# Hybrid attention block: later transposes and norms in TensorE's order, loads ordered by need, casts and memsets on Pool, a second output buffer in the last head

## The diff under test

- The first loads: four pieces of x at once, two more when the fourth has landed; weight block 0 when x piece 1 has landed, block 1 after piece 3, block 2 after piece 4 has landed and the norms are in order. The table of sliding-window biases is issued at the start of the fourth stage instead of after it.
- The statistics and the norms of the next 512 tokens are placed by delays (`later`) all through the stage, one norm at a time.
- The high part's cast goes to Pool until the second sliding-window group is in order, and back to VectorE after that; `T_SS` goes from 3400 to 4300.
- The zeroing of the heads' padded q and k tiles goes to Pool, over all 128 partitions instead of 64.
- In the differential heads the norm, its scaling and its transposes are placed later (2600, 700 and 1500 become 4000, 1200 and 3500), and the scaling is two products over 128 x 512 instead of four operations over 128 x 128.
- Head 7 accumulates its two softmax maps in two pairs of banks. The output projection of the first 128 channels does 15 of its 16 steps before the last transposes of head 7.
- The filler's cost is counted 1.1 times.

```diff
@@ -344,7 +344,11 @@
         sct = [0]
         pend = set()
 
+        sbo = []
+
         def sbank():
+            if sbo:
+                return sbo[0]
             b = sct[0] % 3
             sct[0] += 1
             return b
@@ -365,14 +369,14 @@
                 pe(c)
 
         def fil_cost():
-            return sum(c for c, _ in fil)
+            return sum(c for c, _ in fil) * 1.1
 
         wtl = {}
 
-        def wload(i):
+        def wload(i, rd=()):
             if i < 17:
                 wtl[i] = wB[i % 3]
-                DMA('pool', wB[i % 3].ap, w_in[i], [], wB[i % 3].all(), 'd_wB%d' % (i % 3))
+                DMA('pool', wB[i % 3].ap, w_in[i], rd, wB[i % 3].all(), 'd_wB%d' % (i % 3))
 
         pct = [0]
 
@@ -387,6 +391,7 @@
                 b = st_['b']
                 wap, wpg = wtl[wi].at(k, c0, c0 + 128)
                 uap, upg = uT.at(k, tc * 512, tc * 512 + 512)
+                assert (k, tc) in normed
                 MM(ps[b], wap, uap, k == 0, k == 15, wpg + upg, [PSR[b]])
                 if k == 15:
                     post()
@@ -401,7 +406,7 @@
                 def split():
                     hi, _ = hi_r.next()
                     lo, _ = lo_r.next()
-                    p.op('dve', lambda e: e.tensor_copy(out=hi.ap, in_=sq.ap), sq.all(), hi.all())
+                    p.op(cast_eng[0], lambda e: e.tensor_copy(out=hi.ap, in_=sq.ap), sq.all(), hi.all())
                     TT(lo.ap, sq.ap, hi.ap, ALU.subtract, sq.all() + hi.all(), lo.all(), eng='pool')
 
                     def ss():
@@ -458,18 +463,20 @@
         def bsub(buf, a0, a1, c0, c1):
             return buf.ap[:, a0:a1, c0:c1], buf.pages(a0 * buf.row, (a1 - 1) * buf.row + c1)
 
-        T_SPLIT, T_SS = 800, 3400
+        T_SPLIT, T_SS = 800, 4300
+        cast_eng = ['pool']
         xv = xT.rearrange("(kc p) s -> p kc s", p=128)
         accD = Buf(104, [128, 512], F32)
         accP = Buf(106, [128, 512], F32)
         sqx_r = BRing('sqx', [Buf(108 + 2 * i, [128, 512], F32) for i in range(4)])
         rtx = Buf(116, [128, 512], F32)
-
-        def x_load(i):
+        normed = set()
+
+        def x_load(i, rd=()):
             if i < 16:
                 tc, pc = i // 4, i % 4
                 b = XPC[i % 6]
-                DMA('sp', b.ap, xv[:, pc * 4:(pc + 1) * 4, tc * 512:(tc + 1) * 512], [], b.all(), 'd_x%d' % (i % 6))
+                DMA('sp', b.ap, xv[:, pc * 4:(pc + 1) * 4, tc * 512:(tc + 1) * 512], rd, b.all(), 'd_x%d' % (i % 6))
 
         def stats(tc, pc):
             b = XPC[(tc * 4 + pc) % 6]
@@ -493,6 +500,7 @@
 
         def norm_x(tc, k0, k1):
             for k in range(k0, k1):
+                normed.add((k, tc))
                 i = tc * 4 + k // 4
                 xa, xp = XPC[i % 6].at(k % 4)
                 ua, up = uT.at(k, tc * 512, tc * 512 + 512)
@@ -500,20 +508,25 @@
                 if k % 4 == 3:
                     x_load(i + 6)
 
-        for i in range(6):
+        for i in range(4):
             x_load(i)
-        for i in range(3):
-            wload(i)
+        x_load(4, XPC[3].all())
+        x_load(5, XPC[3].all())
         for g in range(2):
             zr = kpg[g]
             p.op('dve', lambda e, a=zr[0].ap[64:128, :]: e.memset(a, 0.0), [], zr[0].all())
             p.op('dve', lambda e, a=zr[1].ap[0:64, :]: e.memset(a, 0.0), [], zr[1].all())
             p.op('pool', lambda e, a=vag[g].ap[:, :, 64:66]: e.memset(a, 1.0), [], vag[g].all())
-
-        for pc in range(4):
-            stats(0, pc)
+        stats(0, 0)
+        wload(0, XPC[1].all())
+        stats(0, 1)
+        stats(0, 2)
+        stats(0, 3)
+        wload(1, XPC[3].all())
         stats_fin(0)
         norm_x(0, 0, 16)
+        wload(2, XPC[4].all())
+
         for tc in range(4):
             t0, t1 = tc * 512, tc * 512 + 512
             ka, kpg_ = kpg[0][0].cols(t0, t1)
@@ -534,25 +547,20 @@
             for qi in range(4):
                 qa, qp_ = uq[0].at(qi, t0, t1)
                 jobs.append(qk_chunk(1 + qi // 2, (qi % 2) * 128, tc, [(0, 128, qa, qp_)], drv[:, 0:1])[0])
+            if tc < 3:
+                for pc, dl in enumerate((0, 1500, 5000, 8000)):
+                    later(dl, lambda pc=pc, tc=tc: stats(tc + 1, pc))
+                later(11500, lambda tc=tc: stats_fin(tc + 1))
+                for k in range(16):
+                    later(12500 + 600 * k, lambda k=k, tc=tc: norm_x(tc + 1, k, k + 1))
+            if tc == 3:
+                DMA('sp', tbl.ap, tb_swa.rearrange("p (a b) -> p a b", a=8, b=512), [], tbl.all(), 'd_tbl')
             for ji, jb in enumerate(jobs):
                 for c, fn in jb:
                     fn()
                     pe(c)
                 if tc == 3 and ji in (1, 3, 5):
                     wload(3 + ji // 2)
-                if tc < 3:
-                    if ji in (0, 1):
-                        stats(tc + 1, ji * 2)
-                        stats(tc + 1, ji * 2 + 1)
-                    elif ji == 2:
-                        stats_fin(tc + 1)
-                        norm_x(tc + 1, 0, 4)
-                    elif ji == 3:
-                        norm_x(tc + 1, 4, 10)
-                    elif ji == 4:
-                        norm_x(tc + 1, 10, 16)
-        DMA('sp', tbl.ap, tb_swa.rearrange("p (a b) -> p a b", a=8, b=512), [], tbl.all(), 'd_tbl')
-
         ybuf_v = ybuf.rearrange("(kc p) s -> p kc s", p=128)
 
         def spread(total, attn, bnd):
@@ -647,8 +655,7 @@
         def head_set_init(s_):
             for m in range(2):
                 for t in (dq[s_][m], dk[s_][m]):
-                    r0, r1 = (64, 128) if m == 0 else (0, 64)
-                    p.op('dve', lambda e, a=t.ap[r0:r1, :]: e.memset(a, 0.0), [], t.all())
+                    p.op('pool', lambda e, a=t.ap: e.memset(a, 0.0), [], t.all())
 
         def head_aug(h):
             s_ = h % 2
@@ -684,15 +691,17 @@
                 t = vd[(pr % 2) * 2 + hh]
                 p.op('pool', lambda e, a=t.ap[:, :, 128:130]: e.memset(a, 1.0), [], t.all())
 
-        def diff_head(h, direct=None, hook=None):
+        gsr = cst[:, C_GSROW:C_GSROW + 128]
+        gs_bc = bass.AP(gsr.tensor, gsr.offset, [list(gsr.ap[0]), [0, 4], [1, 128]])
+
+        def diff_head(h, direct=None, hook=None, dbl=False):
             slope = 2.0 ** (-(h + 1))
             s_ = h % 2
             V = vd[((h // 2) % 2) * 2 + h % 2]
             BND = 1600.0
             attn = 2 * sum((512 - max(0, j - 4 * c) * 128) * 0.84 for c in range(4) for j in range(4 * c + 4))
             ratio = max(0.0, (fil_cost() - 8 * BND) / attn)
-            O = psall[:, 6 * 512:8 * 512].rearrange("p (a b) -> p a b", a=4, b=256)
-            PO = [PSR[6], PSR[7]]
+            OB = [(psall[:, b0 * 512:(b0 + 2) * 512].rearrange("p (a b) -> p a b", a=4, b=256), b0) for b0 in (6, 4)]
             q = []
             ats = {}
 
@@ -715,12 +724,14 @@
 
             def back(c, m, j, et):
                 jk = max(0, j - 4 * c)
+                O, ob = OB[m if dbl else 0]
+                PO = [PSR[ob], PSR[ob + 1]]
                 if j == 0:
                     fill(BND)
                 for b in range(jk, 4):
                     ea, ep = et.cols((b - jk) * 128, (b - jk) * 128 + 128)
                     va, vp = V.at(j, 0, 129)
-                    MM(O[:, b, 0:129], ea, va, j == 0 and b % 2 == 0, j == 4 * c + b, ep + vp, [PSR[6 + b // 2]], skip=True)
+                    MM(O[:, b, 0:129], ea, va, j == 0 and b % 2 == 0, j == 4 * c + b, ep + vp, [PSR[ob + b // 2]], skip=True)
                 N = (4 - jk) * 128
                 pe(N * 0.42)
                 fill(ratio * N * 0.42)
@@ -739,7 +750,7 @@
                 at = ats[c]
                 for b in range(4):
                     STT(od.ap[:, b, :], O[:, b, 0:128], l4[:, b:b + 1], at.ap[:, b, :], ALU.mult, ALU.add,
-                        [PSR[6 + b // 2], lr] + at.all(), od.all())
+                        [PSR[ob + b // 2], lr] + at.all(), od.all())
                 TT(sqd_b.ap, od.ap, od.ap, ALU.mult, od.all(), sqd_b.all())
                 s4, sr = sm_next()
                 p.op('dve', lambda e: e.reduce_sum(out=s4, in_=sqd_b.ap, axis=mybir.AxisListType.X), sqd_b.all(), [sr])
@@ -747,16 +758,15 @@
                 def fin1():
                     ACT(s4, s4, AF.Ln, [sr], [sr], scale=1.0 / 128, bias=EPS)
                     ACT(s4, s4, AF.Exp, [sr], [sr], scale=-0.5)
-                    later(700, fin2)
+                    later(1200, fin2)
 
                 def fin2():
                     yt, _ = ytk_r.next()
                     assert not pend.intersection(yt.all())
                     pend.update(yt.all())
-                    for b in range(4):
-                        STT(yt.ap[:, b, :], od.ap[:, b, :], s4[:, b:b + 1], cst[:, C_GSROW:C_GSROW + 128], ALU.mult,
-                            ALU.mult, od.all() + [sr, 'gs'], yt.all())
-                    later(1500, lambda: fin3(yt))
```

(31 more changed lines are left out.)

## What the kernel has to compute

```python
u = rms_norm(h, g_attn)                       # h: (2048 tokens, 2048) f32 per core
z = u @ w_in                                  # 4352 columns
qa, ka, va, qd, kd, vd = split(z)             # 16 q heads and 2 kv heads of 64; 8 diff heads
qa, ka, qd, kd = per-head rms_norm of each    # over 64 channels
ya = sliding_window_attention(qa, ka, va, sinks)      # window 128, ALiBi
od = softmax(q1 k1) v - lam * softmax(q2 k2) v        # 8 heads, causal, v of width 128, ALiBi
yd = rms_norm(od, g_sub) * (1 - lam_init)             # over 128 channels of each head
h = h + concat(ya, yd) @ w_out
u2 = rms_norm(h, g_ffn); h = h + (silu(u2 @ w_gate) * (u2 @ w_up)) @ w_down   # 5632 wide
h = h + sigmoid(rms_norm(h, g_ple) @ w_ple_gate) * rms_norm(p @ w_ple_proj, g_ple_out)
```

## Where the time went without the edit

| quantity | value |
|---|---|
| median time of 3 runs | 3484.07 us (3482.01 to 3486.09) |
| the profiled execution | 3485.29 us, span of its slowest core 3483.7 us |
| PE busy | 3244.1 us (93%) |
| DVE / ACT / POOL busy | 1308.2 / 956.5 / 474.3 us (38 / 27 / 14%) |
| 0 to 200 us: PE / DVE / ACT busy | 123.1 / 121.0 / 75.1 us |
| 200 to 440 us | 192.6 / 179.2 / 131.6 us |
| 440 to 1040 us | 531.2 / 325.8 / 359.7 us |
| 1040 to 1160 us | 93.3 / 48.8 / 62.9 us |
| granted TensorE clock, 0 to 200 us in steps of 40 | 1.00, 0.83, 0.87, 0.85, 0.93 |
| granted TensorE clock, 1040 to 1160 us in steps of 40 | 0.83, 0.87, 0.91 |

### Profiler output for the unedited kernel

How to read it: one execution, slowest core, us unless ns; L and a number is a source line. 1 busy time by engine, 2 the same in 40 slices (tenths; PEclk the granted TensorE clock), 3 DMA queues, 4 the chain that set the end, 5 groups by cost and what they waited for, 6 DMA issues and landing times.

```text
span 3483.7 us, 48640 instructions; the slowest of 8 cores (3463.2 to 3483.7 us)
## 1 busy us (share of the span) xinstructions
PE 3244.1 (93%) x17564; PEld 1591.7 (46%) x17564; DVE 1308.2 (38%) x2391; ACT 956.5 (27%) x1696; POOL 474.3 (14%) x452
## 2 busy tenths in 40 slices
PE   3887788888887999999999999999999999999999
PEld 1343555555544444444444444444444444444444
DVE  5757755555564344232222200022222231000455
ACT  2455455566665334100000001010000000111211
POOL 3421011111110232000000011100000000111333
PEclk9898999999998999999999999999999999999999
DMA  6231201010133677333444486644444443655853
GB/s 174 64 81 32 50 8 31 20 32 20 28 65 101 171 186 176 73 73 73 77 81 78 97 179 138 148 99 76 82 82 75 73 90 80 148 142 112 235 171 113
DMA packets 80682, 333.63 MB, mean 96 GB/s; under 512 B 8288, under 2 KB 16736, under 8 KB 60736
## 3 DMA queue, kind: packets, MB, share of 16 engines
q0 software_dynamic: 24288, 177.68, 28.7%
q1 hardware_dynamic: 56160, 152.83, 13.4%
HBM read 441.04 MB, written 66.58 MB: 146 GB/s over the span
## 4 chain that ended last, share of the span: by engine, by line
PE 80%; DVE 9%; DMA 4%; issue 3%; ACT 3%; DVEq 0%; POOL 0%; SPq 0%; ACTq 0%; POOLq 0%
PE psall L202 79%; DVE arena L228 4%; DVE arena L225 2%; ACT arena L222 2%; DMA arena<-w_down 2%; DMA arena<-xT 1%; DMA arena<-vbuf 1%; PE psall L206 1%; DMA arena<-tb_swa 1%; DVEq L102 0%; DVE arena L404 0%; DVE arena L651 0%; POOL arena L225 0%; DVE sm L745 0%; DVE sm L232 0%
## 5 line engine op out<-in xcount | busy, mean ns | idle before, releaser
L202 PE MATMUL psall<-arena 128*128 128x512 bf16 (+2 forms) x17068 | 3173.7, 347 | 90.7 <-DVE arena L225 33.1
L202 PEld LDWEIGHTS psall<-arena 128*128 128x128 bf16 x17068 | 1552.6, 99 | 1693.1 <-issue 177.2
L225 DVE TENSOR_TENSOR arena<-psall,arena 128x512 f32<-128x512 f32 x668 | 444.5, 686 | 1581.6 <-PE psall L202 1556.6
L222 ACT ACTIVATE arena<-arena 128x512 f32<-128x512 f32 (+2 forms) x608 | 402.4, 671 | 1437.3 <-DVE arena L225 1366.1
L222 ACT ACTIVATE arena<-psall 128x512 bf16<-128x512 f32 (+5 forms) x952 | 487.2, 555 | 331.0 <-PE psall L202 324.0
L225 POOL TENSOR_TENSOR arena<-arena 128x512 f32<-128x512 f32 (+2 forms) x248 | 371.4, 1499 | 1210.6 <-ACT arena L222 466.2
L225 DVE TENSOR_TENSOR arena<-arena 128x512 bf16<-128x512 f32 (+2 forms) x334 | 301.6, 904 | 186.1 <-ACT arena L222 168.3
L222 ACT ACTIVATE arena<-arena,cstt 128x1024 bf16<-128x1024 f32 x64 | 73.4, 1148 | 708.6 <-DVE arena L225 708.6
L236 POOL DMA_DIRECT2D arena<-w_gate x44 | 23.4, 532 | 818.4 <-PE psall L202 797.5
L228 DVE SCALAR_TENSOR_TENSOR arena<-psall,cstt,arena 64x512 bf16<-64x512 f32 (+1 forms) x136 | 101.5, 747 | 19.6 <-ACT arena L222 13.7
L225 DVE TENSOR_TENSOR arena<-arena,cb 128x128 bf16<-128x128 bf16 x256 | 55.2, 235 | 131.3 <-ACT arena L222 129.4
(11 more groups left out here) (42 smaller groups left out, 260.7 us busy)
## 6 DMA issues: line engine op xcount, KB each, us to landing
arena<-w_gate POOLq DMA_DIRECT2D x44, 1024.0 KB, 9.0
arena<-w_up POOLq DMA_DIRECT2D x44, 1024.0 KB, 8.2
arena<-w_down POOLq DMA_DIRECT2D x32, 1408.0 KB, 11.5
hbuf<-arena SPq DMA_DIRECT2D x64, 512.0 KB, 9.4
arena<-hbuf SPq DMA_DIRECT2D x64, 512.0 KB, 11.1
arena<-w_in POOLq DMA_DIRECT2D x17, 1024.0 KB, 8.0
arena<-xT SPq DMA_DIRECT2D x16, 1024.0 KB, 8.6
arena<-xT SPq DMA_DIRECT2D x32, 512.0 KB, 5.9
```

Of the source, the lines that this page charges most:

```text
L202: p.op('pe', lambda e: e.matmul(out, lhsT=lhsT, rhs=rhs, start=start, stop=stop, skip_group_check=skip), reads, writes)
L222: p.op('act', lambda e: e.activation(out=out, in_=in_, func=func, **kw), reads, writes)
L225: p.op(eng, lambda e: e.tensor_tensor(out=out, in0=in0, in1=in1, op=op), reads, writes)
```

## Measured

Run time went down by 1.5%.

The changed kernel takes 3431.66 us (median of 4 runs, 3429.16 to 3435.48) against 3485.08 us for the kernel before on the same chip: ratio 0.9851, 95% interval 0.9831 to 0.9870. Medians are over all executions; the ratios leave out those in which half of the chip ran at a lower clock, and without these no median here would move by more than 3 us.

What follows compares the result with a forecast made beforehand. The prediction took TensorE standing behind VectorE in the first 1,130 us as the bound; 13 + 18 + 8 + 25 + 6 + 10 - 10 = 70 us gave 3414 us, range 3376 to 3452 in 8 cases of 10.

Steps and rivals of the forecast that it cites:

- the first and the last gain: First loads of x and weights, 13 us; last head's second output banks and early projection, about 10 us.
- the stages: First projections: norms spread and casts gone leave VectorE about 28 us a stage; three overlapped stages gain 18 us in all.
- the heads: Attention: three longer delays and two products instead of four remove about 25 of 36.5 us of transposes' waits.
- the sliding-window groups: Sliding-window transposes, 42.9 us of waits, keep their delay and gain 6 us only from the lighter VectorE queue.
- the 10 us charged for Pool: Full-height memsets and casts on Pool, whose elementwise operations are slow: a cost of 10 us.
- Start: First loads: only four x pieces and one weight block are needed first; 13 us taken from a 35.90 us wait.
- The bias table: Its 18.79 us on the chain is issued a stage earlier: 8 us gained.
- The last head: Second pair of output banks and projection started before the last transposes: about 10 us, then ScalarE's exponentials limit.
- the feared wait of 3.5 us for each of 44 casts on Pool: TensorE waits for each chunk's square split: 154 us lost against 80 gained, about 3558 us; slower given 0.06.

## Review

### Why the prediction was right, and where its sum was not

The forecast was 3414 us, 3376 to 3452, and the kernel took 3431.66 us, 53 us less than before where 70 were forecast. The direction and the range held. Of the sum behind them only the first and the last gain held; the stages and the heads fell, the sliding-window groups were far too small, the 10 us charged for Pool were not there, and two steps of the change had no term: the filler's factor of 1.1 and the longer delay ahead of the block-of-ones matmuls. That the total lies in the range owes much to luck: some 50 us that stages, table and heads fell short stand against some 35 that the other terms gave more.

**The main cause of the outcome.** The kernel gained 53 us in three places: 13.9 us at the start, because TensorE's first matmul no longer waits for six x pieces and three weight blocks at once; 25.9 us in the two sliding-window groups, where casts and zeroing left VectorE and the delay ahead of the block-of-ones matmuls grew; and 13.8 us in the last heads and the start of the output projection. The differential heads, which hold the largest reserve of the change, gave about 1 us, because their gain was taken back by one factor in the same change, by which the projections mixed in as filler are spent too early: with the filler counted once instead of 1.1 times, all else as changed, the kernel took 3392.62 us, 39 us less again.

**Start, 13 us forecast, 13.9 measured.** The estimate was made from the ratio of needed to fetched megabytes: 35.90 us of waiting for x became 22.33. Held. The two held-back pieces are then waited for in the second stage, which the forecast did not charge (33.3 us from the first sum over channels to the second, 31.3 before).

**Stages of 512 tokens, 18 us forecast, 4.9 us lost.** The forecast took VectorE's work per stage (28 us of about 37.7) as what limits a stage. That step failed: VectorE is busy for 26.7 us of the last stage's 40.3 us in the changed kernel and 29.0 of 37.7 before. The stage is limited by single results for which TensorE waits. Ten norms, released together when ScalarE has the scaling factor, run from 103.85 us on and hold back the one VectorE operation at 114.35 us that frees the bank TensorE needs: a wait of 5.43 us. Taking work off VectorE does not shorten that: with the cast put back on VectorE the three stages took 110.7 us, with it on Pool 111.9. The loss needs two parts of the change together. With squares, sums and norms put back to their old places the three stages took 106.4 us; with the delay ahead of the block-of-ones matmuls put back to 3400 and the norms spread, 106.0; before the change 106.9.

**The bias table, 8 us forecast, 3.1 us seen.** Its load left the chain (18.79 us before, and it now lands in 8.4 us). In the same stretch, from the fourth sum over channels to the first sliding-window store, the longer delay ahead of the block-of-ones matmuls costs 7.0 us: the stretch takes 81.6 us before, 78.5 in the changed kernel and 71.6 with the delay at 3400. With the old delay this step gains 10.0 us (8.2 in the medians of the eight cores), near the forecast; the delay takes most of it away. The table's own share was not measured alone.

**Sliding-window groups, 6 us forecast, 25.9 measured.** The forecast saw only a lighter VectorE queue in general. It took 42.9 us of transposes' waits for those of the sliding-window groups; 26.3 us of them lie there (14.2 and 12.1), most of the rest in the heads. About 9 us are the casts: with the cast back on VectorE the groups took 8.8 us longer. About 7 us in the second group go with the longer delay: alone in the kernel before it shortened that group from 111.6 to 104.0 us, and put back in the changed kernel the group took 107.0 us instead of 100.3. And one wait of 8.4 us at the end of the first group was the zeroing of the heads' tiles, which the forecast booked under the costs. VectorE's timeline in the kernel before:

```profile
309.30 1.76 DVE L651 MEMSET arena<- 64x2048 bf16 x1 [0.48 <-issue]
311.44 1.76 DVE L651 MEMSET arena<- 64x2048 bf16 x1 [0.38 <-issue]
313.69 1.76 DVE L651 MEMSET arena<- 64x2048 bf16 x1 [0.48 <-issue]
315.83 1.76 DVE L651 MEMSET arena<- 64x2048 bf16 x1 [0.38 <-issue]
317.52 1.21 DVE L225 TENSOR_TENSOR arena<-psall,arena 128x512 f32<-128x512 f32 x2
```

and TensorE's beside it:

```profile
318.29 0.59 PE L206 MATMUL psall<-cb,arena 128*128 128x128 bf16 x4 [8.41 <-DVE arena L225]
```

Four memsets stand in front of the addition that releases the transposes. The wait is there in both kernels that zero on VectorE, with the old and the longer delay, and in none of the six that zero on Pool (longest wait of these transposes in that group 1.6 us, with the cast on VectorE). The memsets were not moved by themselves. Of the 25.9 us some 7 are TensorE's own matmuls at a higher granted clock (0.98 of full speed in both groups, 0.91 and 0.95 before); its busy time in the two fell from 161.6 to 154.6 us. On Pool the eight take 14.1 us, twice the area each, and TensorE's waits for Pool did not grow (7.9 us before, 3.0 after, 0 to 1250 us): the 10 us charged for Pool's work were not there, and neither was the feared wait of 3.5 us for each of 44 casts on Pool.

**Heads, 25 us forecast, 1.3 us measured** (6 in the medians of the eight cores). The forecast was that transposes placed later, and two products in place of four operations ahead of them, end TensorE's waits in front of the transposes. The mechanism was right and something stood against it. The transposes' waits did vanish, and that alone is worth more than forecast: with the filler counted once, a head takes 82.8 us with late transposes and 89.8 with early ones (the kernel before with the longer delay alone); at the old delay 85.3 and 89.3. Later transposes and joined products were not run apart. The forecast did not give the factor 1.1 a term. It raises the rate at which filler is spent, so that by the program's own clock heads 0 to 5 run dry 12.5 us before their end, where it was 4.5 us. In the trace 21.9 us pass between the last filler of one head and the first of the next, against 6.5 with the filler counted once; TensorE is idle there for 5.0 us against 0.9, waiting for the emptying of the output banks and for exponentials. A head takes 90.0 us instead of 82.8: 4.9 us more idle time of TensorE, and 2.4 us more for the same matmuls at a mean granted clock of 0.98 instead of 1.00.

**The last head, 10 us forecast, 13.8 measured** from the first store of head 6 to the second `ubuf` store. Between these two points TensorE's waits for VectorE fell from 29.6 us (11.5, 9.8, 7.5 and two small ones) to 16.6 (9.8, 4.0 and 2.8), those for ScalarE rose from 2.6 to 5.5, and its busy time fell by 4.8 us at a granted clock of 0.92 after 0.90. The second pair of output banks and the early projection were not run apart, nor apart from the later transposes of head 6.

**A theory that fell.** With the delay ahead of the block-of-ones matmuls put back to 3400 the changed kernel lost nearly all its gain (3480.48 us), which looked as if that number were the cause of everything. It is not: alone in the kernel before it gave 13 us (3472.46 against 3485.55), and with the filler counted once the totals are equal (3393.84 and 3392.62 us with 3400 and 4300), because 9.8 us gained ahead of the first sliding-window store are lost again behind it, 2.5 us a head among them. Where the filler is spent early the short delay costs 10 us a head: 3 of them a wait that comes back in each head, VectorE idle for 3.12 us at a head norm with the emptying of the output banks behind it, and some 4 the same matmuls at a granted clock of 0.93 instead of 0.98.

### What to carry to other kernels

Where TensorE is kept busy by filler, the filler has to last to the end of the section; a gain made by moving one wait shows only if the next wait in line still has filler to stand in its place. Count per repeated section how long it runs without filler, on the program's own clock, before you believe a share of busy time. And undo one number at a time on more than one baseline: here one constant was worth 49 us beside another and 1 us without it, and the 1 us was a gain in one stage and a loss in the next.

### What the runs showed of the hardware

VectorE's norms were slowed by Pool's subtractions beside them. In the changed kernel's trace ten norms of one form took 10.46 us (1.05 us each) from 103.85 us on, while Pool ran three casts and three subtractions, and five more took 3.39 us (0.68 us each) from 115.02 us on, while Pool was idle (from 113.1 to 123.6 us). Pool's timeline there:

```profile
110.76 0.79 POOL L409 CAST arena<-arena 128x512 bf16<-128x512 f32 x1 [1.55 <-ACT arena L222]
111.70 1.41 POOL L225 TENSOR_TENSOR arena<-arena 128x512 bf16<-128x512 f32 x1
123.56 1.62 POOL L225 TENSOR_TENSOR arena<-arena 128x512 f32<-128x512 f32 x1 [10.46 <-ACT arena L222]
```

The subtractions do it, not the casts. In the front part of the changed kernel, on all eight cores, 307 norms with nothing on Pool beside them took 0.74 us on average from start to end, 49 that met only a cast 0.75, and 154 that met a subtraction or a sum 1.33. Of a cast and a norm it is the cast that took longer, 0.85 us beside a norm against 0.62 alone. Pool had the subtractions before the change too, so the casts are not why the 64 norms cost 54.0 us instead of 47.3: with the casts back on VectorE the norms still cost 52.9 us, and with the norms back in their old places and the casts on Pool 48.2. Spreading the norms through the stage puts more of them beside Pool's subtractions and sums. The Trainium skill, "SBUF — State Buffer", section "Who interferes with whom", says that a VectorE instruction with two inputs in SBUF contends with a Pool instruction that reads SBUF; the norms have two such inputs, and the trace agrees, by 1.33 against 0.74 us beside subtractions and sums, and by the longer cast beside a norm.
